# Bias windows of a hybrid decoder layer: shifted rows copied in DRAM in place of a reversal on TensorE

### What is the reference?

```python
mod = (silu(c) @ w_ada + b_ada)                 # 6 x 1024: shift, scale, gate, twice
h = rms_norm(x, pre_mix_w) * (1 + scale1) + shift1
q, k, v, xs, z, bm, cm, dt = split(h @ w_in)
dist = (arange(128)[:, None] + 128) - arange(256)[None, :]
bias = rel_bias[bucket(max(dist, 0))]           # 8 heads x 128 queries x 256 keys
sc = q . k * scale + bias;  sc = where(valid, sc, -1e30)    # window 128, blocks of 128
a = softmax_with_sink(sc) @ v;  s = mamba2_ssd(xs, z, bm, cm, dt)
x = x + gate1 * rms_norm(concat(a, s) @ w_out)
# and then a gated MLP with a causal convolution: w_up (1024 x 5632), w_down (2816 x 1024)
```

### What was edited?

The store of the bias vectors moves from GpSimd's queue to SyncE's. It goes to a new DRAM tensor; from there one transfer from DRAM to DRAM writes, for each of 8 heads, 128 copies of the row of 384 values, each stored 385 elements after the one before. Read with a stride of 384 from element 127 on, row p of the copy then gives the window of query p in the right order, so the reversal matrix, the four matmuls of `bias_flip`, their four evacuations and their semaphores go. The copy is issued after the late vectors, within the loads of unit 2, and the windows are loaded after the weights of unit 4. The first attention step now waits for the windows. Apart from this, ScalarE evacuates block 7 of x ahead of the split of the first weight unit, where it did so behind it, and one load of constants goes.

```diff
     squares = np.concatenate([
-        np.eye(P), i[:, None] <= i[None, :], i[:, None] > i[None, :], np.eye(P)[::-1]], axis=1)
+        np.eye(P), i[:, None] <= i[None, :], i[:, None] > i[None, :]], axis=1)
...
-    bias_d = nc.dram_tensor("bias_by_distance", (H, EXT), f32).ap()
+    vec_d = nc.dram_tensor("bias_by_distance", (H, EXT), f32).ap()
+    bias_d = nc.dram_tensor("bias_rows_shifted", (H, P * (EXT + 1)), f32).ap()
...
-            sp.dma_start(sq[:, :], squares[:, 0:3 * P]).then_inc(s_const, 16)
-            sp.dma_start(flip, squares[:, 3 * P:]).then_inc(s_const, 16)
+            sp.dma_start(sq[:, :], squares).then_inc(s_const, 16)
...
             load_chunk(2)
+            sp.wait_ge(s_exs, 1)
+            sp.dma_start(vec_d, ext_sb).then_inc(s_bd, 16)
             load_x(6)
...
+            def store_bias_rows():
+                sp.wait_ge(s_bd, 16)
+                sp.dma_start(bass.AP(bias_d.tensor, 0, [[P * (EXT + 1), H], [EXT + 1, P], [1, EXT]]),
+                             bass.AP(vec_d.tensor, 0, [[EXT, H], [0, P], [1, EXT]])).then_inc(s_bd, 16)
+            def load_bias_windows():
+                sp.wait_ge(s_bd, 32)
+                for e in range(2):
+                    src = bass.AP(bias_d.tensor, 4 * e * P * (EXT + 1) + P - 1,
+                                  [[EXT, P], [P * (EXT + 1), NPAIR], [1, 2 * P]])
+                    sp.dma_start(bias[:, :, e, :], src).then_inc(s_bw, 16)
...
                 if n == 2:
                     sp.wait_ge(s_hlo, KT)
                     load_late()
+                    store_bias_rows()
+                if n == 4:
+                    load_bias_windows()
                 for chunk_no in {2: [6], 3: [7], 4: [8], 5: [9, 10], 6: [11]}.get(n, []):
                     load_chunk(chunk_no)
...
-            pool.wait_ge(s_exs, 1)
-            pool.dma_start(bias_d, ext_sb).then_inc(s_bd, 16)
...
-            pool.wait_ge(s_bd, 16)
-            for e in range(2):
-                src = bass.AP(bias_d.tensor, 4 * e * EXT, [[1, P], [EXT, NPAIR], [1, 2 * P]])
-                pool.dma_start(bias[:, :, e, :], src).then_inc(s_bw, 16)
...
             x_evacuate(NB - 2)
+            x_evacuate(NB - 1)
             split_hi(0)
-            x_evacuate(NB - 1)
...
-            for j in range(NPAIR):
-                act.wait_ge(s_flp, j + 1)
-                act.activation(bias[:, j], bank(4 + j).rearrange("p (e k) -> p e k", e=2), ACT.Copy)\
-                    .then_inc(s_bias, 1)
...
+                if u == 0:
+                    dve.wait_ge(s_bw, 32)
...
-            def bias_flip():
-                pe.wait_ge(s_bw, 32)
-                pe.wait_ge(s_mod, 1)
-                for j in range(NPAIR):
-                    pe.matmul(bank(4 + j), flip, bias[:, j], start=True, stop=True).then_inc(s_flp, 1)
...
-                    if n == 1 and k == 2:
-                        bias_flip()
...
                     pe.wait_ge(s_acc, 6)
-                    pe.wait_ge(s_bias, NPAIR)
```

More of the change, by code:

```diff
@@ L140, in hybrid_layer_kernel @@
         ident, upper, strict = sq[:, 0:P], sq[:, P:2 * P], sq[:, 2 * P:3 * P]
-        flip = scratch[:, 3840:3968]
         raw_dt = scratch[:, 3968:4032].rearrange("p (k h) -> p k h", k=KT)
@@ L355, in hybrid_layer_kernel @@
         s_wm = [sem(f"middle_w_out_loaded{i}") for i in range(2)]
-        s_bd, s_bw = sem("bias_vectors_stored"), sem("bias_windows_loaded")
+        s_bd, s_bw = sem("bias_rows_stored"), sem("bias_windows_loaded")
         s_xr = [sem(f"x_reloaded{i}") for i in range(2)]
@@ L373, in hybrid_layer_kernel @@
         s_ext, s_exs = sem("bias_vectors_in_psum"), sem("bias_vectors_ready")
-        s_flp, s_bias = sem("bias_flipped"), sem("bias_ready")
         s_dtT, s_dtn = sem("dt_evacuated"), sem("dt_transposed")
@@ L710, in _ @@
             pool.wait_ge(s_pool, 3)
-            for b in range(2):
+            for b in range(NB):
                 x_rstd(b)
-            pool.wait_ge(s_exs, 1)
-            pool.dma_start(bias_d, ext_sb).then_inc(s_bd, 16)
-            for b in range(2, NB):
-                x_rstd(b)
-            pool.wait_ge(s_bd, 16)
-            for e in range(2):
-                src = bass.AP(bias_d.tensor, 4 * e * EXT, [[1, P], [EXT, NPAIR], [1, 2 * P]])
-                pool.dma_start(bias[:, :, e, :], src).then_inc(s_bw, 16)
             def decay_mask(i):
@@ L796, in _ @@
         def _(act):
-            act.wait_ge(s_const, 48)
+            act.wait_ge(s_const, 32)
             act.activation(ca[:, 1, :], ca[:, 0, :], ACT.Silu).then_inc(s_cs, 1)
@@ L1940, in _ @@
         def _(pe):
-            pe.wait_ge(s_const, 48)
+            pe.wait_ge(s_const, 32)
             def x_transpose(b):
```

### Where does the old version spend its time?

The page is one execution under the profiler, slowest core; times in us unless marked ns, Lnnn a source line. Parts: engine busy times, 40 slices in busy tenths (PEclk is TensorE's granted clock), DMA queues, the critical chain, the costliest instruction groups (busy, mean ns, idle before and its releaser), DMA issues.

```text
span 1153.1 us, 14878 instructions
## 1 busy us (share of the span) xinstructions
PE 1083.7 (94%) x5104; PEld 872.5 (76%) x5104; DVE 870.6 (76%) x1126; ACT 557.4 (48%) x1011; POOL 243.0 (21%) x234
## 2 busy tenths in 40 slices
PE   2699999999997999969999999999999999999997
PEld 1678876666675888747888888888888888888885
DVE  5779667677548767587998888888988876776687
ACT  3532145545654565575454554445454455454453
POOL 2100001211112343114333333333334100000012
PEclk9899899999998999979999999999999999999999
DMA  9979411011143222105435343434343496623224
GB/s 341 298 231 323 148 37 37 1 38 37 38 127 111 92 74 96 51 37 146 152 126 169 118 163 110 164 109 164 109 164 109 162 361 224 233 96 100 93 91 165
DMA packets 116591, 156.94 MB, mean 136 GB/s; under 512 B 15292, under 2 KB 75325, under 8 KB 116541
## 3 DMA queue, kind: packets, MB, share of 16 engines
q1 hardware_dynamic: 116221, 155.23, 40.2%
q0 software_dynamic: 320, 1.06, 0.3%
HBM read 125.29 MB, written 30.98 MB: 136 GB/s over the span
## 4 chain that ended last, share of the span: by engine, by line
PE 84%; DVE 7%; ACT 2%; DMA 2%; issue 2%; POOL 1%; SPq 1%; DVEq 0%; POOLq 0%; ACTq 0%
PE ps L2328 34%; PE ps L1995 23%; PE ps L2393 18%; PE ps L2034 2%; PE ps L2060 1%; PE ps L2048 1%; PE ps L2174 1%; DVE big L1298 1%; DMA raw<-in_w_in_dram 1%; DMA scratch<-in_rel_bias_dram 1%; ACT big L997 1%; DVE big L1669 1%; PE ps L2272 1%; PE ps L2100 1%; DMA big<-in_w_up_dram 0%
## 5 line engine op out<-in xcount | busy, mean ns | idle before, releaser
L1995 PE MATMUL ps<-a_hi,w_hi 128*128 128x512 f32 x416 | 143.4, 423 | 12.1 <-DVE a_lo L1358 7.0
L1995 PE MATMUL ps<-a_lo,w_hi 128*128 128x512 f32 x416 | 132.5, 397 | 0.0
L1995 PE MATMUL ps<-a_hi,w_lo 128*128 128x512 f32 x416 | 131.8, 395 | 0.0
L2393 PE MATMUL ps<-w_hi,a_hi 128*128 128x512 f32 x308 | 119.9, 389 | 0.2 <-DVE a_lo L1828 0.2
L2393 PE MATMUL ps<-w_hi,a_lo 128*128 128x512 f32 x308 | 119.8, 389 | 0.0
L2393 PE MATMUL ps<-w_lo,a_hi 128*128 128x512 f32 x308 | 119.8, 389 | 0.0
L1995 PEld LDWEIGHTS ps<-a_hi,w_hi 128*128 128x128 f32 x416 | 73.5, 193 | 34.1 <-issue 22.8
L1210 ACT ACTIVATE w_hi<-raw 128x512 fp32r<-128x512 f32 x77 | 48.7, 632 | 98.4 <-PE ps L2393 87.5
L1130 ACT ACTIVATE scratch<-ps 128x512 f32<-128x512 f32 x88 | 52.3, 594 | 89.8 <-PE ps L2328 89.8
L1995 PEld LDWEIGHTS ps<-a_hi,w_lo 128*128 128x128 f32 x416 | 79.2, 190 | 18.1
L1995 PEld LDWEIGHTS ps<-a_lo,w_hi 128*128 128x128 f32 x416 | 79.5, 191 | 17.8
(11 more groups left out here) (247 smaller groups left out, 2416.9 us busy)
## 6 DMA issues: line engine op xcount, KB each, us to landing
big<-in_w_ada_dram SPq DMA_DIRECT2D x24, 1024.0 KB, 8.9
raw<-in_w_up_dram SPq DMA_DIRECT2D x22, 512.0 KB, 5.1
big<-in_w_up_dram SPq DMA_DIRECT2D x22, 512.0 KB, 4.7
big<-in_w_down_dram SPq DMA_DIRECT2D x22, 512.0 KB, 6.3
down_weight_sums<-big SPq DMA_DIRECT2D x22, 512.0 KB, 3.5
raw<-down_weight_sums SPq DMA_DIRECT2D x44, 256.0 KB, 2.7
ffn_hidden<-big SPq DMA_DIRECT2D x21, 512.0 KB, 2.6
big<-ffn_hidden SPq DMA_DIRECT2D x21, 512.0 KB, 8.5
```

What stands on the lines that cost most here:

```text
L1995: mm = pe.matmul(out, lhs_of[a], rhs_of(b, j), start=first and p == 0, stop=last and p == 2)
L2393: mm = pe.matmul(bk, a[:, ts], rhs_op(s)[w], start=fresh and m == 0, stop=last and m == 2, skip_group_check=s // KH in (J6, J3, J7))
```

### How fast was the old version?

| | us |
|---|---|
| median of 3 runs (1150.5 to 1151.52) | 1151.18 |
| the profiled execution, its own time | 1154.91 |
| its span | 1153.1 |
| TensorE matmul busy | 1083.7 (94%) |
| VectorE busy | 870.6 (76%) |
| ScalarE busy | 557.4 (48%) |
| GpSimd busy | 243.0 (21%) |

### What was expected?

The prediction took the first 140 us to be bound by TensorE's chain, then by transfers of the fourth unit's weights. Terms -5.5 us won, +5.5 of new wait, +0.5 gave no change: 1151.7 us, range 1146 to 1157.

### Did it help?

Run time went up by 0.55%.

| | before | after |
|---|---|---|
| median, us | 1151.29 (1150.5 to 1151.52, 5 runs) | 1157.72 (1156.27 to 1158.95, 5 runs) |
| ratio | | 1.0055, 95% interval 1.0043 to 1.0067 |
| profiled execution, us (span) | 1154.91 (1153.1) | 1158.95 (1156.9) |
| second trace of before, us (span) | 1151.98 (1150.2) | |

The account below looks back on a forecast made before the run.

Parts of the forecast that it names:

- half a microsecond lost: Fourth weight unit: its low part ready at about 93.2 us against 92.7 before, entered in the sum as +0.5 us.
- the waiting term: TensorE at the fourth weight unit: the 5 to 5.7 us won are spent waiting for its weights, +5.5 us.
- The earlier start, 1.6 to 2.3 us: Kernel start: evacuating first and loading the first weight without 1 MB of windows starts the projection 1.6 to 2.3 us earlier.
- The reversal, 3.43 us on the path: TensorE in the first 140 us: dropping the reversal's fp32 matmuls takes 3.43 us off the chain.
- The wait moves to the fourth unit's weights: Fourth unit: 3.4 us of slack, transfers 2 us earlier but 5.9 us later through the copy; low part ready at about 93.2.
- The windows among the modulation chunks, with 3 us of slack: Modulation chunks: windows (1.05 MB) add 3 to 4 us of transfers; sums had about 3 us of slack at the last.
- The strongest way to slower: Copy takes twice its estimate, each row read and written in DRAM: fourth unit 6 us late, 1157 us.

Follow-up runs that it names:

- second trace of before: The kernel before, unchanged, profiled once more: 1151.98 us (one run), span 1150.2 us.

### Why was the prediction wrong?

The forecast was no change, 1151.7 us with a range of 1146 to 1157, made of three terms: 5 to 5.7 us won up to the fourth weight unit, the same amount waited there for weights held back by the copy, and half a microsecond lost. The measured time is 1157.7 us, +6.4 us (ratio 1.0055). The step that failed is the waiting term: the copy was priced at 5.9 us and took 11.3, and the restart at half clock behind the wait was priced at nothing.

**The main cause** is the copy from DRAM to DRAM, ahead of a load in a transfer queue that had only 4 us of slack. TensorE waited 8.9 us for the fourth unit's weights and ran on at half clock. Without the copy, and with all else of the change kept, the kernel took 1147.2 us (ratio 0.9957); with the copy moved behind the last modulation chunk 1146.3 us (0.9953); with the copy alone added to the kernel before, 1161.9 us (1.0081). The kernel without the copy still has the later windows and the wait for them, so these are not what made it slower.

Where the 6.7 us between the spans lie, from a trace of before whose execution was near the median (1151.98 us) and the trace of after, whose execution was 1.2 us above its own:

| reached at, us | before | after | difference |
|---|---|---|---|
| first product | 52.49 | 50.62 | -1.9 |
| start of the fourth unit (end less 48 products) | 91.5 | 94.5 | +3.0 |
| end of the fourth unit | 102.36 | 107.42 | +5.1 |
| gate sum within the seventh unit | 133.83 | 140.49 | +6.7 |
| end of the span | 1150.2 | 1156.9 | +6.7 |

Point by point:

- *The earlier start, 1.6 to 2.3 us:* right. It is 1.9 us between these traces. The evacuation order alone, in the kernel before, gave 0.15% (ratio 0.9985, interval 0.9977 to 0.9994), 1.7 us, most of it. The other reason that the prediction gave, the first weights loaded without 1 MB of bias windows beside them, is not seen to bring anything: with the order alone changed and these windows still there, the first product started at 50.61 us, as in the kernel after.
- *The reversal, 3.43 us on the path:* right. Start and reversal make 5.3 us, and the two kernels that have both without an early copy (none at all, and the copy moved behind the last chunk) gained 4.9 and 5.4 us.
- *The wait moves to the fourth unit's weights:* right in kind. The first part of the step that failed is its size: "1024 rows of 1536 bytes, at 266 GB/s 5.9 us, an estimate that counts the bytes once". It took the rate of transfers that run on all 16 DMA engines. The copy kept about 8 busy (8.4), in 11.3 us, and the load behind it landed 7.0 us later (92.1 in place of 85.1), although the transfers ahead of the copy were issued 1.9 us earlier. The 5.9 us would have given 4.0. This is 3 us of the miss. With the rows ordered so that the 128 shifts are outermost and not the 8 heads, 12.5 engines were busy, the copy took 8.8 us and the kernel 1154.4 us (1.0018 of before). So the spread is 0.37 of the 0.98% between the changed kernel and the one without the copy. The rest stays even then: TensorE still waited 6.1 us for these weights and restarted at half clock. The Trainium skill, DMA: Bandwidth & Descriptors, section Why a DMA increments its semaphore by 16 and not by 1, has the rule that a transfer is split over the largest number of engines up to 16 that divides the slowest dimension of both its sides, here the 8 heads. The trace agrees with that rule: 8.0 engines were busy with the copy's packets when it was issued behind the last chunk.
- *A term was left out, the second part of the step that failed: the clock after the wait.* The granted clock fell to 0.50, the lower of its two levels (1.2 GHz), in the 8.9 us of idle time, and the fourth unit took 12.96 us in place of 10.93 (+2.0 us). The trace of before had shown the same at its first products, where a pair took 1.05 us at 55 us and 0.61 later. The forecast held a wait of 5.5 us, and waits of that size did cost this: 4.8 us with the copy alone in the kernel before, 6.1 us with its rows reordered, and 2.6 us in the unit behind each.
- *The last 1.6 us* come after the fourth unit. A half-clock stretch at about 120 us is 6.8 us long in the trace of after and 3.4 us in this trace of before, but 6.8 us also in its first trace, so these 1.6 us are not shown to belong to the change. It was 6.8 us in all three kernels that have the copy early (the changed one, the one with its rows reordered, the kernel before with the copy added), and 3.4 us in the three others that were traced, so a link is not excluded either.
- *The windows among the modulation chunks, with 3 us of slack:* they cost nothing in the changed kernel, whose TensorE came late to the last sum. Without the copy it waited 0.8 us for that sum, and 0.3 us where the windows too were moved behind it, so by these traces they are worth half a microsecond at most.
- *The strongest way to slower*, a copy of twice its estimate with 1157 us: the copy did take nearly twice its estimate (11.3 for 5.9 us), but that 1157 us is close to the measured time is luck. The fourth unit began 3.0 us late and not 6; the restart and the last 1.6 us, which that sum did not hold, made up the rest. The reason given, that each row is both read and written in DRAM, was not tested by itself. What the runs show is that about half of the engines did the work, and that with more of them the copy still took 8.8 us, which leaves room for it.

One more trap was in the start. The profiled execution of before took 1154.9 us, 3.6 above its median, with its first weights 1.9 us late. Against it the slack of the fourth unit read 3.4 us, where the trace near the median gives 4.0, and the span of the kernel after seems to be only 3.8 us longer, where the medians differ by 6.4.

### What carries over to other kernels?

Price a transfer by the engines that it will really use, not by its bytes and the rate of the loads around it: with the 8 heads as the outermost dimension the same 1.57 MB took 11.3 us in place of 8.8, and the load behind it landed 3.0 us later. What joins an ordered queue is paid by the next load with little slack: here the copy cost 9 us when it was added alone to the kernel before, and about 11 us within the change (ratio 1.0055 against 0.9957 without it), but nothing that could be measured when it ran 45 us later. So place new transfers behind the last tight load. And add to any forecast wait of several microseconds the restart at half clock, and compare the profiled execution's time with the median before taking slacks from it.

### What did the runs show of the hardware that was not expected?

- A copy from DRAM to DRAM of 1024 rows of 1536 bytes, each 4 bytes off the alignment of the last, ran at 148 GB/s with 8.0 engines busy (1.57 MB in 10.6 us, 83 ns a packet, part of the time with a load beside it), and at 178 GB/s with 12.5 busy when its outermost dimension was 128 (8.8 us, 108 ns a packet, with other transfers beside it). That is 1.2 times the rate, or 1.3 times that of the changed kernel, where the same copy took 11.3 us with 8.4 engines busy. What held the second back (the 128-fold reading of the same rows, the unaligned writes, or the transfers beside it) was not tried.
- A load of 2048 packets of 256 bytes that took 4.2 us from first to last packet in the kernel before was drawn out to 10.0 us behind the copy, at a DMA share of 0.54 to 0.91. It came in two parts, 512 packets from 81.8 to 85.6 us and 1536 from 87.8 to 91.8, and between them 8 to 9 engines were busy. That the idle ones are those that had no part in the copy fits this, but the packets do not name their engine; SyncE's issue of the load's second half also lasted until 87.0 us.
- The restart at half clock did not grow with the wait: behind waits of 8.9, 6.1 and 4.8 us a unit of 48 matmuls took 12.96, 13.54 and 13.57 us, where it takes 10.93.
- Two executions of one kernel differed by 1.9 us in when the first weights landed, and by 2.9 us in their spans.
